# Two raw buffers for T1 and one for B22 in the seven-product projection

### Which function is being tuned?

```python
def fc_mixer(h, w_in, conv_w, w_out, rows, row_len):
    bsz, L, _ = h.shape
    proj = h @ w_in
    u_a, z_a, b_b, c_b, v_b, z_b = jnp.split(proj, 6, axis=-1)
    ...
    y_a = y_a * jax.nn.silu(z_a)
    y_b = b_b * dwconv3(c_b * v_b, conv_w, rows, row_len)
    y_b = y_b * jax.nn.silu(z_b)
    return jnp.concatenate([y_a, y_b], axis=-1) @ w_out
```

### What was edited?

Before, T1 had one raw buffer and B22 had two, which alternated from pair to pair. After, T1 has the two and B22 has one. GpSimd's accumulating transfer for T1 is issued for pair n + 2 in turn n, that for T3 for pair n + 1, and the two quarters loaded for them have semaphores of their own. SyncE loads T1's quarter first in each pair and B22's last.

```diff
-        b22_raw = (qraw[6], flat(raw_w[:, :, :])[:, 3584:4096])
+        t1_raw = (qraw[4], flat(raw_w[:, :, :])[:, 3584:4096])
...
-        def weights_pool(pool, n):
-
-            pool.wait_ge(t_landed, 32 * (n - 1))
-            for slot, kt0, col, summed in ((T1, 0, PAIR_COLS[n][0], t1_summed), (T3, 4, PAIR_COLS[n][1], t3_summed)):
-                pool.dma_start(qraw[slot].rearrange("p (k n) -> p k n", n=P), fc_src[:, kt0:kt0 + 4, col:col + P],
-                               accum_op=ALU.add).then_inc(summed, 16)
+        def t1_pool(pool, n):
+
+            pool.wait_ge(t1_landed, 16 * (n - 1))
+            if n > 2:
+                pool.wait_ge(v_sums, 2 * n - 5)
+            col = PAIR_COLS[n][0]
+            pool.dma_start(t1_raw[n % 2].rearrange("p (k n) -> p k n", n=P), fc_src[:, 0:4, col:col + P],
+                           accum_op=ALU.add).then_inc(t1_summed, 16)
+
+        def t3_pool(pool, n):
+
+            pool.wait_ge(t3_landed, 16 * (n - 1))
+            col = PAIR_COLS[n][1]
+            pool.dma_start(qraw[T3].rearrange("p (k n) -> p k n", n=P), fc_src[:, 4:8, col:col + P],
+                           accum_op=ALU.add).then_inc(t3_summed, 16)
...
-            dve.tensor_tensor(qraw[T2], b22_raw[n % 2], qraw[T1], ALU.add).then_inc(v_sums, 1)
+            dve.tensor_tensor(qraw[T2], qraw[B22], t1_raw[n % 2], ALU.add).then_inc(v_sums, 1)
...
-            weights_pool(pool, 2)
+            t1_pool(pool, 2)
+            t3_pool(pool, 2)
+            t1_pool(pool, 3)
...
                 if n < 23:
-                    weights_pool(pool, n + 1)
+                    t3_pool(pool, n + 1)
+                if n < 22:
+                    t1_pool(pool, n + 2)
...
             left, right = PAIR_COLS[n]
+            if n > 3:
+                sp.wait_ge(lo_ready, pair_base(n - 2) + T1 + 1)
+                sp.wait_ge(v_sums, 2 * (n - 4) + 1)
+            else:
+                sp.wait_ge(lo_ready, n + 1)
+            if n > 2:
+                sp.wait_ge(t1_summed, 16 * (n - 2))
+            quarter_load(sp, t1_raw[n % 2], 0, right, t1_landed)
             slot_wait(sp, n, B11)
             quarter_load(sp, qraw[B11], 0, left, half_landed[0])
             slot_wait(sp, n, B21)
             if n > 2:
                 sp.wait_ge(v_sums, 2 * (n - 2))
             quarter_load(sp, qraw[B21], 4, left, half_landed[1])
-            sp.wait_ge(lo_ready, pair_base(n - 2) + B22 + 1 if n > 3 else 4)
-            quarter_load(sp, b22_raw[n % 2], 4, right, half_landed[1])
             slot_wait(sp, n, T3)
-            quarter_load(sp, qraw[T3], 0, right, t_landed)
-            slot_wait(sp, n, T1)
-            quarter_load(sp, qraw[T1], 0, right, t_landed)
+            quarter_load(sp, qraw[T3], 0, right, t3_landed)
+            slot_wait(sp, n, B22)
+            quarter_load(sp, qraw[B22], 4, right, half_landed[1])
```

More of the change, by code:

```diff
@@ L273, in build_step @@
         half_landed = [sem(f"half_landed{k}") for k in range(2)]
-        t1_summed, t3_summed, t_landed, v_sums = sem("t1_summed"), sem("t3_summed"), sem("t_landed"), sem("v_sums")
+        t1_summed, t3_summed, t1_landed, t3_landed, v_sums = (
+            sem("t1_summed"), sem("t3_summed"), sem("t1_landed"), sem("t3_landed"), sem("v_sums"))
         s_done, s_hi = sem("s_done"), sem("s_hi")
@@ L903, in part_hi @@
                 quarter_wait(act, n, {B11: 0, B21: 1, B22: 3}[r])
-            elif r in (T1, T3):
-                act.wait_ge(t1_summed if r == T1 else t3_summed, 16 * (n - 1))
-            else:
-                act.wait_ge(v_sums, 2 * (n - 2) + {T2: 1, T4: 2}[r])
-            act.activation(qhi[r], b22_raw[n % 2] if r == B22 else qraw[r], ACT.Copy).then_inc(hi_ready, 3 if (n, r) == (23, B22) else 1)
+            elif r == T3:
+                act.wait_ge(t3_summed, 16 * (n - 1))
+            else:
+                act.wait_ge(v_sums, 2 * (n - 2) + {T1: 1, T2: 1, T4: 2}[r])
+            act.activation(qhi[r], t1_raw[n % 2] if r == T1 else qraw[r], ACT.Copy).then_inc(hi_ready, 3 if (n, r) == (23, B22) else 1)
         def part_lo(dve, n, r):
             dve.wait_ge(hi_ready, pair_base(n) + r + 1)
-            dve.tensor_tensor(qlo[r], b22_raw[n % 2] if r == B22 else qraw[r], qhi[r].bitcast(F32), ALU.subtract).then_inc(
+            dve.tensor_tensor(qlo[r], t1_raw[n % 2] if r == T1 else qraw[r], qhi[r].bitcast(F32), ALU.subtract).then_inc(
                 lo_ready, 3 if (n, r) == (23, B22) else 1)
-        def weights_pool(pool, n):
-            pool.wait_ge(t_landed, 32 * (n - 1))
-            for slot, kt0, col, summed in ((T1, 0, PAIR_COLS[n][0], t1_summed), (T3, 4, PAIR_COLS[n][1], t3_summed)):
-                pool.dma_start(qraw[slot].rearrange("p (k n) -> p k n", n=P), fc_src[:, kt0:kt0 + 4, col:col + P],
-                               accum_op=ALU.add).then_inc(summed, 16)
+        def t1_pool(pool, n):
[10 more added lines that the diff above has]
+                           accum_op=ALU.add).then_inc(t3_summed, 16)
         def weights_dve(dve, n):
```

### Where does the old version spend its time?

How to read it: one execution, slowest core, us unless ns; L and a number is a source line. 1 busy time by engine, 2 the same in 40 slices (tenths; PEclk the granted TensorE clock), 3 DMA queues, 4 the chain that set the end, 5 groups by cost and what they waited for, 6 DMA issues and landing times.

```text
span 1195.4 us, 19396 instructions
## 1 busy us (share of the span) xinstructions
PE 1094.4 (92%) x6931; PEld 1014.5 (85%) x6931; DVE 884.7 (74%) x1577; ACT 559.6 (47%) x1154; POOL 332.0 (28%) x451
## 2 busy tenths in 40 slices
PE   4997999979898899999989999999999999879997
PEld 3796989878888887878989999999999999857785
DVE  2678888868787897937769696969787878766454
ACT  5343233323333343226456656566665656565321
POOL 1222211222322220003014443434444444444001
PEclk9898999999899999999999999999999999999999
DMA  9647656656666667523234343434242525272802
GB/s 330 205 107 167 141 141 151 158 122 160 125 154 139 142 184 266 153 59 124 81 111 129 107 124 105 129 90 132 86 134 79 147 75 156 74 269 75 298 19 88
DMA packets 213702, 165.55 MB, mean 138 GB/s; under 512 B 9020, under 2 KB 192676, under 8 KB 213236
## 3 DMA queue, kind: packets, MB, share of 16 engines
q1 hardware_dynamic: 185092, 135.85, 36.9%
q0 software_dynamic: 28096, 28.37, 12.0%
q10 hardware_dynamic: 432, 0.21, 0.1%
HBM read 151.62 MB, written 12.78 MB: 138 GB/s over the span
## 4 chain that ended last, share of the span: by engine, by line
PE 44%; DVE 23%; DMA 12%; ACT 10%; issue 8%; POOL 1%; SPq 0%; DVEq 0%; ACTq 0%; POOLq 0%
PE PS L526 14%; DMA raw_w<-in_fc_w_in_dram 10%; PE PS L1724 9%; PE PS L856 9%; DVE big L1934 4%; DVE big L1911 3%; DVE w_lo L913 2%; ACT big L1845 2%; ACT big L1857 2%; PE PS L1783 2%; DVE w_lo L301 2%; DVE big L1276 2%; PE PS L788 1%; ACT w_hi L295 1%; DMA big<-l_scr 1%
## 5 line engine op out<-in xcount | busy, mean ns | idle before, releaser
L908 ACT ACTIVATE w_hi<-raw_w 128x512 fp32r<-128x512 f32 x154 | 87.6, 621 | 182.6 <-DVE raw_w L929 167.6
L856 PE MATMUL PS<-h_hi,w_hi 128*128 128x320 f32 x352 | 115.7, 329 | 34.6 <-DVE big L1211 34.1
L301 DVE TENSOR_TENSOR w_lo<-raw_w,w_hi 128x1024 fp32r<-128x1024 f32 x84 | 110.6, 1321 | 28.5 <-ACT w_hi L295 27.4
L920 POOL DMA_DIRECT2D raw_w<-in_fc_w_in_dram x44 | 57.6, 1569 | 254.7 <-DMA raw_w<-in_fc_w_in_dram 254.7
L1710 PE MATMUL PS<-h_hi,w_hi 128*128 128x320 f32 x480 | 118.3, 328 | 0.0
L856 PE MATMUL PS<-h_hi,w_lo 128*128 128x320 f32 x352 | 113.0, 321 | 0.0
L856 PE MATMUL PS<-h_lo,w_hi 128*128 128x320 f32 x352 | 112.9, 321 | 0.0
L1710 PE MATMUL PS<-h_hi,w_lo 128*128 128x320 f32 x480 | 109.4, 309 | 0.0
L1710 PE MATMUL PS<-h_lo,w_hi 128*128 128x320 f32 x480 | 109.3, 309 | 0.0
L295 ACT ACTIVATE w_hi<-raw_w 128x1024 fp32r<-128x1024 f32 x84 | 88.0, 1050 | 39.3 <-PE PS L526 33.6
L856 PEld LDWEIGHTS PS<-h_hi,w_hi 128*128 128x128 f32 x352 | 69.5, 197 | 41.1 <-DVE big L1211 38.8
(11 more groups left out here) (275 smaller groups left out, 3003.8 us busy)
## 6 DMA issues: line engine op xcount, KB each, us to landing
raw_w<-in_fc_w_in_dram SPq DMA_DIRECT2D x110, 256.0 KB, 3.3
raw_w<-in_ssd_w_in_dram SPq DMA_DIRECT2D x48, 512.0 KB, 5.1
big<-l_scr SPq DMA_DIRECT2D x40, 512.0 KB, 4.5
big<-in_w_mod_dram POOLq DMA_DIRECT2D x32, 512.0 KB, 5.7
raw_w<-in_fc_w_in_dram POOLq DMA_DIRECT2D x44, 256.0 KB, 5.6
big<-in_w_mod_dram SPq DMA_DIRECT2D x16, 512.0 KB, 8.0
raw_w<-in_fc_w_out_dram SPq DMA_DIRECT2D x16, 512.0 KB, 4.3
raw_w<-in_ssd_w_out_dram SPq DMA_DIRECT2D x16, 512.0 KB, 7.9
```

Source lines behind the costliest of these rows:

```text
L301: dve.tensor_tensor(w_lo[:, slot, :], raw_w[:, slot, :], w_hi[:, slot, :].bitcast(F32), ALU.subtract).then_inc(lo_ready, 1)
L856: mm = pe.matmul(PS[:, BANK[r], 0:HALF], w[:, ws], h, start=(kt == 0 and j == 0), stop=(kt == 3 and j == 2))
L908: act.activation(qhi[r], b22_raw[n % 2] if r == B22 else qraw[r], ACT.Copy).then_inc(hi_ready, 3 if (n, r) == (23, B22) else 1)
L920: pool.dma_start(qraw[slot].rearrange("p (k n) -> p k n", n=P), fc_src[:, kt0:kt0 + 4, col:col + P], accum_op=ALU.add).then_inc(summed, 16)
```

### What were the times without the change?

| What | Value |
|---|---|
| Time, median of three runs | 1198.63 us (1197.52 to 1199.25) |
| Profiled execution, its own time | 1197.17 us |
| Span of its trace | 1195.4 us |
| TensorE busy | 1094.4 us (92%) |
| VectorE busy | 884.7 us (74%) |
| ScalarE busy | 559.6 us (47%) |
| GpSimd busy | 332.0 us (28%) |
| Transfers of `in_fc_w_in_dram` into `raw_w` on the chain that ended last | 10% of the span |
| Load of 256 KB by SyncE, median from issue to landing | 3.3 us |
| Accumulating load of 256 KB by GpSimd, median from issue to landing | 5.6 us |

### What did the forecast say?

The prediction took a closed chain through T1's one buffer to bound pairs 8 to 22. Four turns falling from 61.8 to 53.1 us save 33 in fifteen pairs, less 6 leaves 27: 1172 us, between 1160 and 1185.

### Did it help?

The kernel now needs 3.4% less time.

The kernel after takes 1156.9 us (1155.2 to 1159.95) against 1198.33 us before, now the median of four runs: a ratio of 0.9657, 95% interval 0.9632 to 0.9682, or 41.4 us less. The traced spans are 1195.4 and 1156.7 us, 38.7 apart.

The account below looks back on a forecast made before the run.

Parts of the forecast that it names:

- a closed chain through T1's single buffer: Pairs 8 to 22: T1's buffer freed, load (4.05 us), accumulation (4.75), then T2; four turns took 61.8 us, 15.45 each.
- B22's load takes T1's place and hardly binds: Pairs 8 to 22: B22's load waits for the last low half; new chain estimated 11.3 us, under TensorE's 12.3.
- Four turns in 53.1 us: Pairs 8 to 22: four turns, one of each kind, take 53.1 us against 61.8, 8.7 saved.
- 27 us in all: Pairs 8 to 22: 33 us saved in fifteen pairs, less 6, leaves 27.
- the kinds c, v, b and zb: Four kinds of pair, taken as 12.5, 12.9, 15.2 and 12.5 us; v adds two products (1.6), b about 3.9.
- TensorE's time, 12.3 us for a pair: Pairs 8 to 22: TensorE's own work, 84 matmuls in 12.33 us, against an estimated new chain of 11.3.
- The 6 us that I took off: Pairs 8 to 22: 6 us off the 33 saved, for loads that meet the T3 accumulation and for small waits.
- the earlier pairs are TensorE's and gain nothing: Pairs ahead of pair 8: TensorE bounds them, so no saving was counted there.

### Why was the prediction wrong?

Turn n here means the stretch in which pair n is multiplied and VectorE adds up T2 for pair n + 1.

The main cause of the 41.4 us is that VectorE no longer waits for T1's load and accumulation ahead of T2. In the traces that wait fell from 45.4 to 3.2 us. With T1 loaded and accumulated in the turn before its use again, all buffers as after, for pairs 9 to 23 the kernel took 1183.32 us, which gives back 26.4; for pairs 3 to 8 it took 1166.25, which gives back 9.3. Added up, these are 35.7 of 41.4; what the rest came from was not tried.

- **That a closed chain through T1's single buffer bounds pairs 8 to 22: right.** Before, T1's load and accumulation stood on the chain that ended last in most of these turns, 8.8 us from the load's start to the addition of turn 14. With T1's and T3's semaphores parted in the kernel before and T3's accumulation issued first, that stretch was 11.97 us and the kernel took 1218.58.
- **That B22's load takes T1's place and hardly binds: right.** Ahead of the additions of turns 12 and 13 it takes 3.59 and 2.85 us on the chain after, and VectorE waits at the addition 3 times in 22, 3.2 us in all, the last of them (1.15 us, turn 20) for T1.
- **Four turns in 53.1 us, and 27 us in all from them: near in the sum, partly by luck.** They took 54.18 us, and from turn 8 to turn 22 the kernel won 27.9. But the steps from addition to addition, turns 12 to 15, were 14.50, 14.45, 15.21 and 10.02 us where I had 12.5, 12.9, 15.2 and 12.5 for the kinds c, v, b and zb, so that misses of either sign made up for each other. TensorE's time, 12.3 us for a pair, was no floor for the turn of kind zb. VectorE's modulation updates (1.28 us each, six in the four turns, 7.4 us) had no term in the sum. The 6 us that I took off stood for loads that meet the T3 accumulation; what showed was a low half on VectorE that ran 4.2 to 4.6 us beside GpSimd's two products instead of 0.68, in turns 12, 16 and 20. Before, VectorE had stood idle for T1 in much of that time: in turn 12 the products ran from 261.90 to 265.99 us, VectorE waited until 264.87, and the addition behind took 1.69 us instead of 0.69. Without the idle time the stall came into the open.
- **That the earlier pairs are TensorE's and gain nothing: wrong, and this is the step that failed.** By turn 8 the kernel after was 9.8 us ahead. By the addition of turn 2 alone it had won 5.5: a wait of 4.40 us for T1 went, and a wait for modulation weights shrank from 2.53 to 0.88 us. Ahead of the additions of turns 5 and 7 waits of 1.75 and 0.74 us went, and from turn 2 to turn 8 the mean granted clock rose from 0.94 to 1.00. Only turns 2, 3 and 7 kept their length as forecast (15.77, 19.12 and 19.14 us before, 15.76, 19.12 and 19.12 after). I had read the chain from 130 us on, where it lies mostly on TensorE up to turn 8, and took that for all six pairs; the idle time of 4.40 us ended at 93.58 us, ahead of the stretch that I read, and from 79 to 130 us TensorE was busy in only 43.55 of 51.00 us. Of the 45.4 us that VectorE idled ahead of the T2 addition in all, 7.3 lie ahead of turn 8; the prediction counted only the turns from 8 on.

The forecast of 1172 us was thus 15.1 too high. Of that 9.8 are the early pairs, 0.9 the later ones (27.9 for 27), about 1 the rest of the trace (38.7 in spans against 37.7 by turn 22), and 2.7 the difference between the medians (41.4) and the traced executions (38.7). The 0.7 that is left is rounding and the median of the kernel before, 1198.33 us against the 1198.63 that the forecast started from.

### What carries over to other kernels?

When a wait repeats in a loop, take its total over the whole trace from the line that waits, and ask of each stretch how much of it lies there; a chain read in one window says nothing of the turns before it. Where a wait starves TensorE, look at its busy time and granted clock too, not only at its idle time: here, in one stretch, 16.2 us of idle time and 11.7 of busy time went, and the mean granted clock rose from 0.95 to 1.00. Before a wait goes, ask what another engine does meanwhile, because work that hid in the wait may now stand in the way.

### What did the runs show of the hardware?

A VectorE subtraction of two SBUF operands (128x512) took 4.45 us beside two GpSimd products of 128x640 that spanned 3.62 us, and ended 0.55 us after them; alone it takes 0.68. With the products cut to 8 columns none was longer than 0.693 us. It looks like a wait rather than a slower run, and one that lasted through both products. The Trainium skill (SBUF — State Buffer, section "Who interferes with whom") says that a VectorE instruction with two SBUF inputs and a GpSimd instruction that reads SBUF exclude each other, and that the one that comes second is blocked until the first ends. The trace agrees as to the blocking; which came first can't be read here, as the low half's row starts 0.28 us ahead of the products' and spans on GpSimd are rough.

An accumulating transfer of 256 KB took longer as the second of two that GpSimd issued back to back. In the kernel before, where T1's came first, it took 4.40 to 5.61 us on the chain in turns 9 to 22; with T3's issued first it took 5.55 to 7.39.
